# Both layers' new orders joined: padding added to the bias on GpSimd, layer one's blocks spread anew, and ten of twelve z and gate pairs of layer two held in two parts

## The chip, the cores and the metric

The kernel runs on one Trainium2 chip with all 8 of its cores. Each core computes 128 rows of the output: it runs the whole program on a window of 1024 rows of which its own are the last tile (with padding where the window begins ahead of the sequence), so that no core waits for another. The metric is the time of one execution in microseconds of device time, that of the slowest core. Engines are named as in the profile: PE is TensorE (matmuls), PEld its weight loads, DVE is VectorE, ACT is ScalarE, POOL is GpSimd and SP the engine whose queue issues the DMAs.

## What is computed

A trunk of two layers ("layer one" and "layer two" here, indices 0 and 1 in the code) over a sequence of 1024 rows of width 1024. Mixer A is chunked attention with a bias by relative distance, mixer B a grouped sliding window with rotary positions and an attention sink. Cut to what matters:

```python
for l in range(DEPTH):                                   # DEPTH = 2
    h = rmsnorm(x, norm_g[l])
    qa, ka, va, za, qb, kb, vb, zb, ga, gb = split(h @ w_in[l])
    ya = chunked_relbias_attention(qa, ka, va, rel_bias[l])   # 8 heads, band of 9 chunks of 64
    ya = (ya * silu(za)) @ w_a_out[l]
    yb = sliding_window_sink_gqa(rope(qb), rope(kb), vb, sinks[l])  # 8 heads on 2, band of 2 chunks
    yb = (yb * silu(zb)) @ w_b_out[l]
    x = x + (sigmoid(ga) * ya + sigmoid(gb) * yb) @ w_out[l]
return rmsnorm(x, final_g)
# in attention A: scores = q.k / 8 + bias(distance); positions ahead of the sequence are masked out
```

## The kernel before

The work of a layer is a list of units and a list of pieces. A **unit** is the attention of one head (or head pair) for one tile of 128 rows: `qk` on PE (scores), `maxes` on DVE (adds the bias, row maximum), `exps` on ACT, `recips` on DVE, `probs` on POOL (scales by the inverse sum), `tr` on PE (transposes the probabilities), `p_hi` on ACT and `p_lo` on DVE (the transposed block as a high and a low half in fp32r), `av` on PE. Layer one has 40 units of kind A (8 heads by 5 tiles; 8 of them see 4 tiles of keys, 32 see 5) and 20 of kind B; layer two, of which only the last tile of rows is needed, has 8 and 4.

A **piece** is a part of the input projection: 8 matmul steps over the 1024 rows of a weight block, or a multiple. Weight blocks of 128 columns come by DMA from SP's queue into one of a few slots. PE works in fp32r with three products (`mm3`, L822 to L825: high by high, high by low, low by high), so each block needs a high half (a rounded copy, L722 on POOL or L1132 on ACT) and a low half (raw minus high, L728 on POOL or L1421 on DVE). In layer two the z and gate blocks (zA, zB, gA, gB) and the QA and QB blocks are **whole** instead: PE multiplies the raw fp32 blocks, in pairs (L868).

Every engine runs its own instructions in order. The order is written as steps: at step s PE does `qk` of unit s, then the pieces that a table (`FILL`) puts into s, then `tr` of unit s-2 and `av` of unit s-3. A piece with a rotation or a tanh is staged: DVE writes it to the buffer `rc` (L1480 to L1491 rotates, L1503 finishes z) and PE turns it by a transposition (`turn`, L886). In layer two the turns of z and QA stand ahead of the fill pieces of the next step, those of rotated blocks behind them. `SPLIT_AT` gives the step at which a block is split into halves, `SPLIT_ORDER` and `split_done` what PE waits for (`lo_pool`, `lo_dve`).

In POOL's step stand the sinks of unit s+1 (L770, a copy into the scores of a B unit that waits for the transposition of the unit that had the buffer), the splits of layer two, `probs` of unit s, `corners` (masks the bias of the next head) and the splits of layer one. In DVE's step stand the sums of unit s-4 (`y_add`, L1554), `maxes` and `recips` of s, evacuations and rotations of the piece before, `p_lo` of s-2, the gating, and the splits.

Masked positions ahead of the sequence are added on PE: in each A unit two matmuls of a ones matrix with the row `pad_bc` (L913), 384 and 128 columns wide (only the first with four keys), accumulate into the scores.

## Time and profile before

| | |
|---|---|
| median of 3 runs | 788.67 us (787.66 to 789.01) |
| the profiled execution | 791.5 us |
| its span, slowest core | 789.7 us (cores 782.8 to 789.7) |
| PE busy | 760.2 us, 96% |
| DVE, ACT, POOL busy | 390.7, 290.4, 294.7 us |
| layer one's steps | up to about 375 us |
| layer two's steps 6 to 15 | 695.4 to 753.5 us |

The span is that of the traced instructions; the execution's time is a little more. All times of the rows below are of this one execution. Shares of busy time are means over stages with different limits.

### The profile page before, as it was taken

The page shows a single profiled execution, that of the slowest core. Times are in us where ns is not written, and L with a number is a line of the kernel's source. Part 1 is how long each engine was busy: PE and PEld are TensorE (multiplying, and loading weights), DVE is VectorE, ACT ScalarE, POOL GpSimd, SP SyncE. Part 2 cuts the span into 40 slices and gives each one's busy share as a digit, 9 for nine tenths or more (in the row PEclk, how much of TensorE's full clock was granted, in tenths as well). Part 3 has the DMA queues.
Part 4 walks back from the last instruction along what each step waited for, and adds up shares of the span by engine and source line. Part 5 has one row for each costly group of instructions (what it writes and reads, how often), then busy time and mean ns, then how long its engine had stood idle before and what let it go on. Part 6 is the DMA issues. An engine that isn't in the chain of part 4 may idle for free.

```text
span 789.7 us, 12781 instructions; the slowest of 8 cores (782.8 to 789.7 us)
## 1 busy us (share of the span) xinstructions
PE 760.2 (96%) x5004; PEld 724.1 (92%) x5004; DVE 390.7 (49%) x983; ACT 290.4 (37%) x696; POOL 294.7 (37%) x278
## 2 busy tenths in 40 slices
PE   8899999899999799998999999999999999989996
PEld 7899999899999799998999999999888889978985
DVE  4864675645577787777511111112146245463432
ACT  4624664544555455555311011111312234443302
POOL 1404551331541555768455442381660032111100
PEclk9999999999999999999999999999999999999998
DMA  8334215111201131112122220323723063745760
GB/s 257 93 85 163 90 44 146 58 30 38 76 6 50 54 108 35 58 52 72 54 60 74 81 81 27 117 72 94 252 107 84 21 212 114 246 158 207 267 240 27
DMA packets 25117, 81.15 MB, mean 103 GB/s; under 512 B 3777, under 2 KB 3777, under 8 KB 25058
## 3 DMA queue, kind: packets, MB, share of 16 engines
q1 hardware_dynamic: 25058, 80.34, 31.4%
q8 instruction: 40, 0.66, 0.3%
q14 instruction: 19, 0.16, 0.1%
HBM read 79.76 MB, written 5.82 MB: 108 GB/s over the span
## 4 chain that ended last, share of the span: by engine, by line
PE 85%; DVE 7%; ACT 2%; POOL 2%; issue 2%; DMA 1%; DVEq 0%; ACTq 0%; POOLq 0%
PE acc L823 20%; PE acc L825 20%; PE acc L824 20%; PE acc L868 5%; PE acc L955 3%; PE acc L940 3%; PE acc L1100 2%; PE acc L1089 2%; PE acc L915 2%; PE acc L910 2%; DMA w_raw<-weights 1%; PE acc L928 1%; PE acc L961 1%; PE acc L944 1%; POOL w_lo L728 1%
## 5 line engine op out<-in xcount | busy, mean ns | idle before, releaser
L823 PE MATMUL acc<-hTb,w_hi 128*128 128x320 f32 x576 | 179.6, 312 | 1.9 <-POOL w_lo L728 1.2
L825 PE MATMUL acc<-hTb,w_lo 128*128 128x320 f32 x576 | 179.4, 312 | 0.0
L824 PE MATMUL acc<-hTb,w_hi 128*128 128x320 f32 x576 | 179.3, 311 | 0.0
L728 POOL TENSOR_TENSOR w_lo<-w_raw,w_hi 128x1024 fp32r<-128x1024 f32 x59 | 142.0, 2407 | 4.9
L722 POOL TENSOR_SCALAR w_hi<-w_raw 128x1024 fp32r<-128x1024 f32 x59 | 67.8, 1149 | 138.2 <-DMA w_raw<-weights 134.8
L823 PEld LDWEIGHTS acc<-hTb,w_hi 128*128 128x128 f32 x576 | 109.5, 190 | 2.5 <-POOL w_lo L728 1.4
L824 PEld LDWEIGHTS acc<-hTb,w_hi 128*128 128x128 f32 x576 | 109.4, 190 | 0.0
L825 PEld LDWEIGHTS acc<-hTb,w_lo 128*128 128x128 f32 x576 | 109.3, 190 | 0.0
L777 POOL TENSOR_SCALAR s<-s,small 128x640 f32<-128x640 f32 (+1 forms) x48 | 37.6, 782 | 164.3 <-DVE small L1531 164.3
L823 PE MATMUL acc<-w_hi,hTb 128*128 128x256 f32 (+1 forms) x256 | 77.5, 303 | 1.2 <-DVE hTb L1414 0.6
L825 PE MATMUL acc<-w_hi,hTb 128*128 128x256 f32 (+1 forms) x256 | 76.7, 300 | 0.0
L824 PE MATMUL acc<-w_lo,hTb 128*128 128x256 f32 (+1 forms) x256 | 76.6, 299 | 0.0
L1543 DVE TENSOR_TENSOR pt<-acc,pt 128x384 fp32r<-128x384 f32 (+2 forms) x88 | 41.0, 504 | 53.5 <-ACT pt L1240 53.2
L1223 ACT ACTIVATE s<-s,small 128x640 f32<-128x640 f32 (+1 forms) x48 | 39.0, 812 | 68.6 <-DVE small L1514 68.5
L1635 DVE SCALAR_TENSOR_TENSOR merged<-gate,acc 128x640 f32<-128x640 f32 x8 | 6.6, 821 | 107.8 <-PE acc L825 107.8
L1240 ACT ACTIVATE pt<-acc 128x384 fp32r<-128x384 f32 (+2 forms) x88 | 35.4, 450 | 49.4 <-PE acc L940 49.2
L823 PEld LDWEIGHTS acc<-w_hi,hTb 128*128 128x128 f32 x256 | 48.9, 191 | 3.2 <-issue 1.1
L825 PEld LDWEIGHTS acc<-w_hi,hTb 128*128 128x128 f32 x256 | 48.8, 191 | 1.6
L824 PEld LDWEIGHTS acc<-w_lo,hTb 128*128 128x128 f32 x256 | 48.8, 191 | 1.5
L868 PE MATMUL acc<-w_raw,h 128*128 128x256 f32 x192 | 43.1, 379 | 0.0
L1308 ACT ACTIVATE gate<-acc 128x640 f32<-128x640 f32 x16 | 11.3, 706 | 84.0 <-PE acc L825 84.0
L1228 ACT ACTIVATE s<-s,small 128x257 f32<-128x257 f32 x48 | 24.1, 505 | 46.6 <-DVE small L1521 46.6
(215 smaller groups left out, 1618.2 us busy)
## 6 DMA issues: line engine op xcount, KB each, us to landing
w_raw<-weights SPq DMA_DIRECT2D x96, 512.0 KB, 4.6
wy_raw<-weights SPq DMA_DIRECT2D x12, 512.0 KB, 5.2
bias<-bias_dram SPq DMA_DIRECT2D x16, 320.0 KB, 4.8
xt<-x SPq DMA_DIRECT2D x8, 512.0 KB, 11.5
bias_dram<-ext_dram SPq DMA_DIRECT2D x1, 2560.0 KB
xr<-x SPq DMA_DIRECT2D x5, 512.0 KB, 9.5
wo_raw<-weights SPq DMA_DIRECT2D x4, 512.0 KB, 9.9
wx_raw<-weights SPq DMA_DIRECT2D x4, 512.0 KB, 9.0
```

The lines of the kernel that those rows point to most:

```text
L722: pool.tensor_scalar(hi, raw, 1.0, 1.0, ALU.mult, ALU.mult).then_inc(hi_pool, 1)
L728: pool.tensor_tensor(lo, raw, hi.bitcast(F32), ALU.subtract).then_inc(lo_pool, 1)
L777: pool.tensor_scalar(s, s, rinv[:, i, 0:1], 1.0, ALU.mult, ALU.mult).then_inc(pr_done, 1)
L823: pe.matmul(dst, stat[0], mov[0], start=first, stop=False)
L824: pe.matmul(dst, stat[0], mov[1], start=False, stop=False)
L825: return pe.matmul(dst, stat[1], mov[0], start=False, stop=last)
L868: mm = pe.matmul(bank(n)[:, 0:256], h7[:, k, :], whole_pair(x.blocks[0], k), start=k == 0, stop=k == KC - 1)
L940: mm = pe.transpose(tr_bank(g)[:, j * P:j * P + P], s_of(t)[:, a:a + P], ident[:, :])
L1223: act.activation(s, s, ACT.Exp, bias=nmax[:, i, 0:1], scale=-1.0, accum_out=esum[:, i, 0:1]).then_inc(ex_done, 1)
L1228: ins = act.activation(s, s, ACT.Exp, bias=nmax[:, i, u:u + 1], scale=-1.0, accum_out=esum[:, i, u:u + 1])
L1240: act.activation(dst, src, copy).then_inc(ph_done, 1)
L1543: dve.tensor_tensor(lo, src, hi.bitcast(F32), ALU.subtract).then_inc(pl_done, 1)
```

## The change

It has four parts.

1. **Padding.** The two matmuls L913 of each A unit go, in both layers. Instead POOL makes `bm` = bias + padding for the unit of the next step (`with_pad`, one addition of 128 by 640, or 512), at the head of its step; `maxes` reads `bm` and waits for it. There are two buffers of `bm` a layer; the bias keeps two buffers where it had three, layer one's scores three where they had four.
2. **Layer one's order.** K1 and Q1 are spread over steps 0 to 8 (were 0 to 7); K3 fills steps 18 to 20, of which 18 and 19 had nothing; QB1 takes 38 to 43 (38 and 39 had nothing) and the z pieces 44 to 61. Blocks 6 to 13 are split by ACT (high) and POOL (low, a step later; vB's low half on DVE). The buffers `rc` and `rs` are double.
3. **Layer two's pairs.** Ten of the twelve pairs of z and gate blocks (all but gA2, gA3 and zB2, zB3) are **parted**: 24 matmuls of 256 columns with high and low halves in place of the whole fp32 product. Two steps ahead ACT writes the high halves into free columns of `hTb`; one step ahead POOL writes the low half of the even block and DVE that of the odd one (into `w_lo`, or `w_hi` for blocks that land in `wy_raw`), each at the end of its step.
4. **Order in layer two's steps.** PE's turns come behind the first piece of a step; POOL's sinks behind `probs`. In the stage after layer one two waits of PE are moved to the place where they are needed.

```diff
-spread(0, k_pieces(0, 1) + q_pieces(1), 0, 7, KC - 1)
+spread(0, k_pieces(0, 1) + q_pieces(1), 0, 8, KC - 1)
...
-spread(0, k_pieces(0, 3) + v_pieces(0, 1, [4, 5, 6, 7]) + q_pieces(3), 20, 27)
+spread(0, k_pieces(0, 3), 18, 20)
+spread(0, q_pieces(3, [0]), 21, 21)
+spread(0, v_pieces(0, 1, [4, 5, 6, 7]), 22, 25)
+spread(0, q_pieces(3, [1]), 26, 27)
...
-spread(0, qb_pieces(0, 1), 40, 44)
-spread(0, z_pieces(), 45, 61)
+spread(0, qb_pieces(0, 1), 38, 43)
+spread(0, z_pieces(), 44, 61)
...
-for n, s in ((6, 1), (7, 3), (8, 7), (9, 9), (10, 15), (11, 20), (12, 26), (13, 27), (14, 29), (15, 31), (16, 37), (17, 38),
+for n, s in ((6, 3), (8, 6), (9, 10), (7, 13), (10, 15), (11, 19), (12, 26), (13, 26), (14, 29), (15, 31), (16, 35), (17, 36),
...
+IN_A = range(EARLY, 14)
+LOW_AT = [{}, {}]
+for s, some in SPLIT_AT[0].items():
+    for n in some:
+        LOW_AT[0].setdefault(s + (n in IN_A), []).append(n)
 LATE1 = W[1, "ab", 0]
...
+PARTED = [w for i, n in enumerate(ZG) if i not in (3, 6) for w in PIECES[n].blocks]
...
-    return n >= NW and BLOCKS[1][n - NW][0] not in ("vA", "kA", "kB", "vB")
+    return n >= NW and n not in PARTED and BLOCKS[1][n - NW][0] not in ("vA", "kA", "kB", "vB")
...
+    LOW_AT[1].setdefault(max(FIRST_USE[n] - 2, -2) + (n in PARTED), []).append(n)
...
-BIAS_BUFS = 3
+BIAS_BUFS = 2
...
-        rc = [at("rc0", [P, 512], F32, 80), at("rc1", [P, 256], F32, 100)]
-        rs = [at("rs0", [P, 512], F32, 82), at("rs1", [P, 256], F32, 186.5)]
+        rc = [[at(f"rc0{i}", [P, 512], F32, 80 + 4 * i) for i in range(2)], [at("rc1", [P, 256], F32, 100)]]
+        rs = [[at(f"rs0{i}", [P, 512], F32, 82 + 4 * i) for i in range(2)], [at("rs1", [P, 256], F32, 186.5)]]
...
-            return "act" if n <= 1 or n in OUT0_LATE or (n >= BEFORE1 and n % 2) else "pool"
+            return "act" if n <= 1 or n in PARTED or n in IN_A or n in OUT0_LATE or (n >= BEFORE1 and n % 2) else "pool"
...
-            return "dve" if n <= 1 or (n >= BEFORE1 and n % 2) else "pool"
-
...
+            if n in PARTED:
+                lo = w_lo[:, s:s + 2, k, :] if s < SLOTS else w_hi[:, s - SLOTS - 8:s - SLOTS - 6, k, :]
+                return [hTb[FIRST_USE[n] % 2][:, k, 256:512].rearrange("p (b c) -> p b c", b=2), lo]
...
+            def with_pad(t):
+
+                w, k0 = len(t.keys) * P, t.keys[0] * P
+                pool.wait_ge(bias_set, head(t) + 1)
+                wait(pool, mx_done, t.g - 1)
+                pool.tensor_tensor(bm_of(t)[:, 0:w], bias[head(t) % BIAS_BUFS][:, SW - w:SW], pad_f[:, k0:k0 + w],
+                                   ALU.add).then_inc(bm_done, 1)
 
...
-                    for t in units[FIRST_B[l]:]:
-                        if t.i == s + 1:
-                            sinks_of(t)
+                    if 0 <= s + 1 < FIRST_B[l]:
+                        with_pad(units[s + 1])
                     if l == 1:
                         for n in SPLIT_AT[l].get(s, ()):
-                            split(n)
+                            if n not in PARTED:
+                                split(n)
                     if 0 <= s < len(units):
                         probs(units[s])
+                    if FIRST_B[l] <= s + 1 < len(units):
+                        sinks_of(units[s + 1])
                     for h in range(l * HEADS + BIAS_BUFS, (l + 1) * HEADS):
-                        if first_of_head(h).i == s + (2, 1)[l]:
+                        if first_of_head(h).i == s + 2:
                             corners(h)
+                    if l == 1:
+                        for n in LOW_AT[l].get(s, ()):
+                            if n in PARTED:
+                                split_lo(n)
                     if l == 0:
                         for n in SPLIT_AT[l].get(s, ()):
-                            split(n)
+                            split_hi(n)
+                        for n in LOW_AT[l].get(s, ()):
+                            split_lo(n)
...
-                    own, k0 = (len(t.keys) - 1) * P, (t.keys[0] - KT[t.l][0]) * P
-                    for a, b in ((0, 384), (384, own + P)):
...
+                    w, k0 = len(t.keys) * P, (t.keys[0] - KT[t.l][0]) * P
+                    for a, b in ((0, 384), (384, w)):
                         dst = scores_psum(t)[:, a:b]
                         pe.matmul(dst, q[:, 0, :], k[:, k0 + a:k0 + b], start=True, stop=False)
-                        if a < own:
-                            end = min(b, own)
-                            pe.matmul(scores_psum(t)[:, a:end], ones[:, :], pad_bc[:, t.keys[0] * P + a:t.keys[0] * P + end],
-                                      start=False, stop=False)
                         mm = pe.matmul(dst, q[:, 1, :], k[:, k0 + a:k0 + b], start=False, stop=True)
                     mm.then_inc(qk_done, 1)
                     return
...
-                    if l == 1:
-                        for n in staged_at(l, s - 1):
-                            if n not in ROPE_NO:
-                                turn(n)
-                    for n, first, end in FILL[l].get(s, ()):
-                        piece(n, first, end)
-                    if l == 1:
-                        for n in staged_at(l, s - 1):
-                            if n in ROPE_NO:
-                                turn(n)
+                    for i, (n, first, end) in enumerate(FILL[l].get(s, [(None, 0, 0)])):
+                        if n is not None:
+                            piece(n, first, end)
+                        if i == 0 and l == 1:
+                            for m in staged_at(l, s - 1):
+                                turn(m)
                     if 0 <= s - LAG_T < len(units):
...
+                    if n in PARTED:
+                        of = [PIECES[m] for m in ZG if FIRST_USE[n] - 2 == ENDS[m] and PIECES[m].blocks[0] in PARTED]
+                        act.wait_ge(pj_done, (of[0].n if of else PN[1, "KV", 0, 6]) + 1)
...
-                wait(dve, rt_ps, STAGE_NO[n] - 1)
+                wait(dve, rt_ps, STAGE_NO[n] - len(rc[x.l]))
...
-                    dve.wait_ge(bias_set, head(t) + 1)
-                    dve.tensor_tensor_reduce(s_of(t)[:, 0:w], scores_psum(t), bias[head(t) % BIAS_BUFS][:, SW - w:SW],
+                    dve.wait_ge(bm_done, bm_no(t))
+                    dve.tensor_tensor_reduce(s_of(t)[:, 0:w], scores_psum(t), bm_of(t)[:, 0:w],
...
-                    for n in SPLIT_AT[l].get(s, ()):
+                    for n in LOW_AT[l].get(s, ()):
                         split_lo(n)
```

How the instructions stand now, at three places. First DVE in layer two, the end of step 5 and the start of step 6 (`pt` is `p_lo`'s target, `h_f` that of `y_add`, the ISA row is `maxes`). Before:

```order
L1543 TENSOR_TENSOR pt_106<-acc,pt_106 128x3x128 [waits ph_done]
L1543 TENSOR_TENSOR pt_106<-acc,pt_106 128x2x128 [waits ph_done]
L1554 TENSOR_TENSOR h_f_53<-acc,h_f_53 64x128 [waits y_half]
L1554 TENSOR_TENSOR h_f_53<-acc,h_f_53 64x128 [waits y_mid]
L1514 ISA s_113,small<-acc,bias_118 128x640 [waits bias_set,qk_done,tr_done]
L1514 ISA small 128x1
L1531 RECIPROCAL small<-small 128x1 [waits ex_done]
```

Now:

```order
L1587 TENSOR_TENSOR pt_106<-acc,pt_106 128x3x128 [waits ph_done]
L1587 TENSOR_TENSOR pt_106<-acc,pt_106 128x2x128 [waits ph_done]
L1465 TENSOR_TENSOR w_lo<-w_raw,hTb_49 128x1024 [waits hi_act]
L1598 TENSOR_TENSOR h_f_53<-acc,h_f_53 64x128 [waits y_half]
L1598 TENSOR_TENSOR h_f_53<-acc,h_f_53 64x128 [waits y_mid]
L1558 ISA s_112,small<-acc,bm_117 128x640 [waits bm_done,qk_done,tr_done]
L1558 ISA small 128x1
```

Between `p_lo` and the sums there is now the low half of zA1 (`hTb` holds the high one).

Second POOL in layer two, the steps from 6 to 9 (L770, now L811, is the sinks copy; L777 and L781, now L818 and L822, are `probs` of an A and a B unit). Before:

```order
L763 TENSOR_TENSOR bias_116<-bias_116,corner 128x2x64 [waits bias_in0]
L770 COPY s_115<-small 128x2 [waits tr_done]
L777 TENSOR_SCALAR s_114<-s_114,small 128x640 [waits ri_done]
L770 COPY s_113<-small 128x2 [waits tr_done]
L781 TENSOR_SCALAR s_115<-s_115,small 128x256 [waits ri_done]
L781 TENSOR_SCALAR s_115<-s_115,small 128x256
```

Now (L803 is `with_pad`, L762 a low half; `w_hi<-wy_raw` is one too, written into a slot of that name):

```order
L803 TENSOR_TENSOR bm_118<-bias_120,pad_f 128x640 [waits mx_done,bias_set]
L818 TENSOR_SCALAR s_112<-s_112,small 128x640 [waits ri_done]
L762 TENSOR_TENSOR w_hi<-wy_raw,hTb_50 128x1024 [waits hi_act]
L818 TENSOR_SCALAR s_113<-s_113,small 128x640 [waits ri_done]
L811 COPY s_114<-small 128x2 [waits tr_done]
L762 TENSOR_TENSOR w_hi<-wy_raw,hTb_49 128x1024 [waits hi_act]
L822 TENSOR_SCALAR s_114<-s_114,small 128x256 [waits ri_done]
L822 TENSOR_SCALAR s_114<-s_114,small 128x256
```

The sinks copy stood ahead of `probs` of the step and now stands behind it, and a low half follows behind both in each step.

Third PE in layer two, step 7: the unit's `qk`, the piece and the turn, and `tr` behind them. Before:

```order
L910 MATMUL acc<-k_85,q_st 128x384 [waits mx_done]
L913 MATMUL acc<-pad_bc,ones 128x384
L915 MATMUL acc<-k_85,q_st 128x384
L910 MATMUL acc<-k_85,q_st 128x256
L913 MATMUL acc<-pad_bc,ones 128x128
L915 MATMUL acc<-k_85,q_st 128x256
L886 MATMUL acc<-ident,rc_120 128x128 [waits rope_o]
L886 MATMUL acc<-ident,rc_120 128x128
L868 MATMUL acc<-wy_raw,h_144 128x256 [waits h7_set,pj_out,w_in17,w_in16]
L868 MATMUL acc<-wy_raw,h_144 128x256 x7
L940 MATMUL acc<-ident,s_115 128x128 [waits pl_done,pr_done]
L940 MATMUL acc<-ident,s_115 128x128 x2
```

Now, the unit and the start of the piece, and further down the piece's end:

```order
L959 MATMUL acc<-k_85,q_st 128x384 [waits mx_done]
L960 MATMUL acc<-k_85,q_st 128x384
L959 MATMUL acc<-k_85,q_st 128x256
L960 MATMUL acc<-k_85,q_st 128x256
L872 MATMUL acc<-hTb_50,hTb_49 128x256 [waits pj_out,lo_dve,lo_pool]
L873 MATMUL acc<-w_hi,hTb_49 128x256
L874 MATMUL acc<-hTb_50 128x256
```

```order
L874 MATMUL acc<-hTb_50 128x256
L935 MATMUL acc<-ident,rc_123 128x128 [waits rope_o]
L935 MATMUL acc<-ident,rc_123 128x128
L984 MATMUL acc<-ident,s_114 128x128 [waits pl_done,pr_done]
L984 MATMUL acc<-ident,s_114 128x128 x2
```

The two matmuls of `pad_bc` are gone; the piece is 24 matmuls in place of 8 whole ones (of two blocks each), waits for low halves of DVE and POOL where it waited for two DMAs, and the turn has moved behind it.

## Rows read from the trace of the kernel before

**Rows 1.** The page's busy times: us, share of the span, instructions of each engine.
```profile
PE 760.2 (96%) x5004; PEld 724.1 (92%) x5004; DVE 390.7 (49%) x983; ACT 290.4 (37%) x696; POOL 294.7 (37%) x278
```

**Rows 2.** PE's waits: line, releaser, us in total, times, longest.
```profile
PE acc L886 <- DVE rc L1491: 4.5, 4, 2.7
PE acc L823 <- POOL w_lo L728: 3.3, 3, 1.6
...
PE acc L886 <- DVE rc L1503: 1.9, 1, 1.9
PE acc L940 <- DVE pt L1543: 1.9, 1, 1.9
```

**Rows 3.** Windows: length, busy us (instructions) by engine, granted clock, DMA share, GB/s.
```profile
150.00:163.00 13.00, 10.90 (x61) 9.87 (x60) 8.91 (x25) 7.13 (x18) 3.34 (x5) 0.87 0.21 66
...
695.40:753.50 58.10, 56.16 (x303) 49.90 (x301) 27.03 (x89) 22.57 (x67) 7.58 (x17) 0.97 0.63 212
```

**Rows 4.** Timeline of PE in a layer-one unit: start, us, instruction.
```profile
85.72 0.34 PE L913 MATMUL acc<-pad_bc,ones 128*128 128x384 f32 x1
85.90 0.34 PE L915 MATMUL acc<-k,q 128*128 128x384 f32 x1
...
86.19 0.22 PE L913 MATMUL acc<-pad_bc,ones 128*128 128x128 f32 x1
86.25 0.33 PE L915 MATMUL acc<-k,q 128*128 128x256 f32 x1
```

**Rows 5.** Instruction groups by form: busy us, mean ns, idle before.
```profile
L728 POOL TENSOR_TENSOR w_lo<-w_raw,w_hi 128x1024 fp32r<-128x1024 f32 x59 | 142.0, 2407 | 4.9
...
L1421 DVE TENSOR_TENSOR w_lo<-w_raw,w_hi 128x1024 fp32r<-128x1024 f32 x5 | 7.4, 1497 | 0.6 <-ACT w_hi L1132 0.4
```

**Rows 6.** Chain of waits, 190 to 210 us: start, us, what.
```profile
194.71 4.55 DMA w_raw<-weights
...
204.77 2.37 POOL w_lo L728
```

**Rows 7.** Chain of waits in layer two: two whole pairs.
```profile
703.79 5.15 PE acc L868 x16
...
719.30 3.46 PE acc L868 x16
```

**Rows 8.** Timeline of PE in a V piece of layer one.
```profile
190.11 0.28 PE L824 MATMUL acc<-w_lo,hTb 128*128 128x256 f32 x1
190.23 0.28 PE L825 MATMUL acc<-w_hi,hTb 128*128 128x256 f32 x1
```

**Rows 9.** Timeline of all engines, layer two, step 9 to 10.
```profile
722.59 0.71 PE L940 MATMUL acc<-ident,s 128*128 128x128 f32 x5
...
723.37 0.19 POOL L770 COPY s<-small 128x2 f32<-128x2 f32 x1 [4.21 <-PE acc L940]
...
723.70 0.89 DVE L1543 TENSOR_TENSOR pt<-acc,pt 128x384 fp32r<-128x384 f32 x2
...
724.42 0.60 PE L868 MATMUL acc<-w_raw,h 128*128 128x256 f32 x2
```

**Rows 10.** Timeline of POOL and DVE, low halves together and alone.
```profile
658.68 2.40 POOL L728 TENSOR_TENSOR w_lo<-w_raw,w_hi 128x1024 fp32r<-128x1024 f32 x1
...
660.65 1.51 DVE L1421 TENSOR_TENSOR w_lo<-w_raw,w_hi 128x1024 fp32r<-128x1024 f32 x1
...
668.58 1.23 DVE L1421 TENSOR_TENSOR w_lo<-w_raw,w_hi 128x1024 fp32r<-128x1024 f32 x1
```

**Rows 11.** Chain of waits in layer two, last steps.
```profile
745.41 0.44 PE acc L944 x4
...
746.33 3.46 PE acc L868 x16
```

**Rows 12.** Timeline in layer two, PE entering step 6, DVE in step 5.
```profile
695.43 0.38 PE L868 MATMUL acc<-w_raw,h 128*128 128x256 f32 x1
...
698.07 0.88 DVE L1543 TENSOR_TENSOR pt<-acc,pt 128x384 fp32r<-128x384 f32 x2
```

More of the change, by code:

```diff
@@ L56 @@
 TAB_STEPS = 17
-MASK_STEPS = 13
+MASK_STEPS = 12
 PI2 = (6.25, 135 / 2 ** 12, 237 / 2 ** 20)
@@ L155, in k_pieces, with q_pieces @@
     return [add_piece(l, "K", p, i, [("kA", p)], [None]) for i in parts or range(3 if l == 0 else 2)]
-def q_pieces(p):
-    return [add_piece(0, "Q", p, i, [("qA", p)], [None]) for i in range(2)]
+def q_pieces(p, parts=(0, 1)):
+    return [add_piece(0, "Q", p, i, [("qA", p)], [None]) for i in parts]
 def kv_pieces(l):
@@ L449, in hi_engine @@
         def hi_engine(n):
-            return "act" if n <= 1 or n in OUT0_LATE or (n >= BEFORE1 and n % 2) else "pool"
+            return "act" if n <= 1 or n in PARTED or n in IN_A or n in OUT0_LATE or (n >= BEFORE1 and n % 2) else "pool"
         def lo_engine(n):
-            return "dve" if n <= 1 or (n >= BEFORE1 and n % 2) else "pool"
-        SPLIT_ORDER = [n for n in range(BEFORE1) if not whole(n)] + [n for s in sorted(SPLIT_AT[1]) for n in SPLIT_AT[1][s]]
+            return "dve" if n <= 1 or n == W[0, "vB", 0] or (n >= BEFORE1 and n % 2) else "pool"
+        SPLIT_ORDER = [*range(EARLY), *(n for s in sorted(SPLIT_AT[0]) for n in SPLIT_AT[0][s]),
+                       *(n for n in range(LATE0, BEFORE1) if not whole(n))] + [n for s in sorted(SPLIT_AT[1]) for n in SPLIT_AT[1][s]]
         NTH = {n: i for i, n in enumerate(SPLIT_ORDER)}
@@ L526, in turned, with rotated @@
             return bank(n).rearrange("p (b s) -> p b s", b=2)
+        def rotated(n):
+            l = PIECES[n].l
+            return [v[l][(ROPE_NO[n] if l == 0 else 0) % len(v[l])] for v in (rc, rs)]
         def rows_of(u):
@@ L886, in turn @@
                         mm = pe.transpose(turned(n)[:, cb, j * P:j * P + P],
-                                          rc[x.l][:, j * wide + cb * P:j * wide + cb * P + P], ident[:, :])
+                                          rotated(n)[0][:, j * wide + cb * P:j * wide + cb * P + P], ident[:, :])
                 mm.then_inc(rt_ps, 1)
@@ L917, in qk @@
                     return
-                if t.m == QT[t.l][0] and t.p % 2 == 0:
-                    half = t.p // 2
-                    last = PN[t.l, "QB", half, 2 if t.l == 0 else 0]
-                    pe.wait_ge(pj_out, max(OUT_NO[last], OUT_NO[PN[t.l, "KV", 0, 6]]))
+                if t.p % 2 == 0 and (t.l == 1 or t.m % 2):
+                    of = PN[t.l, "QB", t.p // 2, (t.m - NA) // 2 if t.l == 0 else 0]
+                    pe.wait_ge(pj_out, max(OUT_NO[of], OUT_NO[PN[t.l, "KV", 0, 6]]))
                 wait(pe, mx_done, t.g if t.i == FIRST_B[t.l] else t.g - 1)
@@ L995, in gates_and_branches @@
                         n = W[0, name, i]
+                        if i == 0 and br == 1:
+                            pe.wait_ge(pj_out, max(v for n, v in OUT_NO.items() if PIECES[n].l == 0))
                         pe.wait_ge(*split_done(n))
@@ L1474, in rope @@
                 dve.wait_ge(pj_done, n + 1)
-                wait(dve, rt_ps, STAGE_NO[n] - 1)
+                wait(dve, rt_ps, STAGE_NO[n] - len(rc[x.l]))
                 if x.kind == "KV":
                     dve.wait_ge(vb_hi, KV_NO[n])
-                both = [v[x.l][:, 0:nt * wide * HALF] for v in (rc, rs)]
+                both = [v[:, 0:nt * wide * HALF] for v in rotated(n)]
                 for dst, tb in zip(both, (cos_t, sin_t)):
```

40 lines of the change are left out of this document (24 added, 16 removed).

## The prediction

> **What bounds the kernel now.** I read the page first: of the span of 789.7 us TensorE (PE) works in 96%, VectorE (DVE) in 49%, GpSimd (POOL) in 37% [rows 1]. So a matmul that goes is worth its own length, and work put on POOL or DVE is free as long as PE does not come to wait for it. Second, the list of PE's waits: turns that wait for a rotated block (4.5 us in 4 waits), blocks whose low half POOL hasn't finished (3.3 us in 3), one transposition behind DVE's low half (1.9 us) [rows 2]. Third, the table by stage: from 150 to 163 us PE works 10.90 of 13.00 us at a mean granted clock of 0.87, which is where steps 18 and 19 of layer one have nothing to fill with; from 695.4 to 753.5, steps 6 to 15 of layer two, PE is busy 56.16 of 58.10 us, while DVE has 27.03 and POOL only 7.58 [rows 3]. The last row is the tempting one: POOL and DVE look free there. But a busy share is not a place in a queue, and what matters below is where in its queue each engine gets the new work.
>
> **The bias matmuls.** In a unit with five keys the first of them starts at 85.72 and the next matmul at 85.90, the second at 86.19 and the next at 86.25 [rows 4]: 0.18 + 0.06 = 0.24 us a unit (0.18 where there are four keys and only the wide one stands). Layer one has 32 units of the first kind and 8 of the second: 32 x 0.24 + 8 x 0.18 = 9.1 us. In layer two it would be 8 x 0.24 = 1.9 us, but from 697 us on DVE sets the pace there (below), so I take 0.6 (bounds 0 and 1.9). In their place POOL adds padding to bias for 48 units. No such instruction is in the trace; the nearest is POOL's low half, two inputs over 1024 columns in 2407 ns [rows 5], so 640 columns are about 1.5 us as an estimate. That is 48 x 1.5 = 72 us on an engine with 295 us of work; it is issued a step ahead of the unit's maximum, so I cost it at 0. The cover is PE's work of the step that lies between; if it went, each late one would cost up to 1.5 us. The bias now has two buffers and not three, but a buffer comes free with POOL's sum, a step before the maximum did it, so that a load still has nearly two steps: 0 as well. The waits moved in the stage after layer one are for work long done: 0.
>
> **Layer one's new order.** Steps 18 and 19 get a K block: the wait of 1.9 us goes [rows 2], and so does the stretch at 1.2 GHz that follows it. Of the stage's 13.00 us at 0.87 some 13.00 x 0.13 = 1.7 are clock [rows 3]; together 3.6 us. The second rc/rs buffer should take part of the 4.5 us of turns (one wait alone is 2.7); I take 3.0, bounds 0 and 6 (with the clock that comes back). Against that stand splits that now end close to their use: two low halves on POOL, of vA3 and qA3, come about 0.7 us late by my tally of their queue: +1.4. The kB/vB pair is worse. Before, its DMA went out at 194.71, took 4.55, and POOL's last low half ended at 207.14 [rows 6], which is the longest of the waits for it, 1.6 us [rows 2]. In the new order the V piece that frees the slot ends at step 25, and the matmuls that stand between it and the first use of the new block come to about 8.9 us, against 4.6 of DMA, ACT's high part, POOL's probs and its sum ahead of the low part, 2.4 for that, and what ACT and DVE have ahead in their queues: a stall of 3.3 to 4.5, so +2.2 on the 1.6. Sum for layer one: -9.1 - 3.6 - 3.0 + 1.4 + 2.2 = -12.1 us, bounds -7 (stalls as long as the queues allow, no turn saved) and -18 (none of the stalls, all of the turns with their clock).
>
> **The parted pairs.** A whole pair takes PE 3.46 us [rows 7]. A pair in parts is 24 matmuls of 256 columns, as layer one's V pieces have them: these follow each other by 0.12 us [rows 8], so 24 x 0.12 = 2.9 us, and ten pairs save 10 x 0.58 = 5.8 us of PE.
>
> **What they cost.** Each pair needs two high halves (on ACT, which is not near its limit) and two low ones, one on POOL (2407 ns), one on DVE (1497 ns on average) [rows 5]. The order shows where DVE's stands: behind the low half of pt, p_lo, of the same step. That instruction cannot run before PE has done the transposition of its step, and the low half is wanted by PE's first piece of the next. So a chain that was not there now closes inside each step. In the step from 9 to 10, PE's transposition starts at 722.59, DVE's p_lo (behind ACT's copy) starts at 723.70 and ends at 724.59, two us after the transposition's start; PE meanwhile goes through av and the next qk and is at the next piece at 724.42, only 1.83 us after [rows 9]. With 1.23 us of DVE's low half behind p_lo [rows 10] the piece can start no earlier than 3.25 us after the transposition, 1.4 later than now.
>
> And it will not be 1.23. POOL's low half is let go by the sinks copy, which stands ahead of it and waits for the same transposition (0.19 us at 723.37 [rows 9]): it starts about 0.9 us after the transposition and ends at 3.3. Where DVE's low half met POOL's in the trace, it began at 660.65 in the middle of POOL's 658.68 + 2.40 and took 1.51; alone, at 668.58, 1.23. The first ended 1.08 after POOL's end, as if it had only started then [rows 10]. The Trainium skill says so as a rule (SBUF — State Buffer, section "SBUF: two separate sides"): the port pair that VectorE and GpSimd share is an exclusive lock for a whole instruction, which a VectorE operation with two SBUF inputs needs against a GpSimd one that reads SBUF, and the loser blocks fully. The pair of rows agrees; by the rule DVE waits out all that is left of POOL's, without it the two would run side by side. I go by the rows: 3.3 + 1.08 and some handing over, 4.6 us after the transposition against 1.83 now, **+2.8 a step** (bound below 1.4). In steps 12 and 13 there is neither qk nor sinks ahead: now 0.92 from transposition to piece [rows 11], then 3.3: +2.4 each; from 11 to 12 the lock still bites, 4.6 for 0.92: +3.7.
>
> The entry: at 695.43 PE starts step 6's piece at once. After, it needs the low half behind DVE's p_lo at 698.07 + 0.88 [rows 12]: 698.95 + 1.23 = 700.2, **+4.8**. What was lost next goes: the wait for the turn of step 7 (1.9 [rows 2]), and the clock, which left that piece at 5.15 us instead of 3.46 [rows 7]. So 6 to 7 is +2.8 - 1.9 - 1.7 = -0.8. Four steps from 7 to 11 at +2.8: 11.2. Sum for layer two: 4.8 - 0.8 + 11.2 + 3.7 + 2 x 2.4 - 5.8 - 0.6 = +17.3. To this comes the clock. Of the places above where PE idles for about two us, the one in the stage from 150 us and the one just ahead of 703.79 are followed by a stretch at 1.2 GHz (half of the 2.4) [rows 3, 7]; PE would now idle for some 3 us at seven places. At 1.7 us each that is 0 to 12; I take +3, two of the seven: both known cases speak for it, but two are few. Layer two: **+20.3**, bounds +9 (no lock, no clock) and +29.
>
> **The sum.** -12.1 + 20.3 = +8.2 on the profiled execution, 791.5 us, whose span is 789.7: 799.7. That execution lies 2.8 above the median of 788.67, so the median should be about **797**.
>
> **Rivals.** First, *no lock*: DVE's low half runs beside POOL's in 1.23. Six steps lose 1.4 instead of 2.8 and the idle moments are too short for the clock, so layer two's loss is 20.3 - 8.4 - 3 = 9, and with layer one's 12 the median is about 786. The point where it decides is a loss of 12 us, some 1.9 a step; [rows 10] speak against it. It ends faster than before. Second, *the low halves gate nothing*: PE stays the last to arrive, the parts give 5.8 and layer one 12.1: 771. It decides where p_lo and the low half both end before PE's qk, so under 1.8 us after the transposition. For it speaks POOL's 7.58 us in that stage [rows 3]; against it the place behind p_lo. Third, *the clock*: after nearly each wait PE runs at 1.2 GHz, six more us: 804. For it speaks the piece at 703.79 [rows 7]. Fourth, *POOL's adds come late*: with the splits of a step ahead in its queue the sum for a unit misses its maximum in some 8 steps of layer one at 0.7 to 1 us and the gain there falls by 7 to about 5: 804 too. POOL's 37% [rows 1] speaks against it.
>
> **Chances.** Likeliest case 0.42, at 797, own range 790 to 804. No lock 0.22, nothing gated 0.08, clock 0.18, late adds 0.10. The range that leaves out two in ten goes from 781 to 809. What a measurement of this kernel tells from no change is about 0.2%, 1.6 us. Faster: 0.08 of the second and 0.14 of the first, 0.22; same 0.06; slower 0.72.
>
> **What would show it.** Right, if PE's list of waits has, at the line of the parted pieces, seven to nine waits of 2 to 3 us for DVE's low half (one of them at about 697), if DVE's low half takes over 2 us where POOL's runs and 1.2 where not, and if the spacing of the two key matmuls of a unit has lost 0.24 us with no wait for POOL's sum. Wrong, if the stage of steps 6 to 15 is under 65 us long (it is 58.1), or if layer one ends less than 7 or more than 18 us earlier.

## The result and the profile after

The changed kernel takes about 817 us (816.7 and 817.7) against 788.8: 1.036 of the time before (95% interval 1.0338 to 1.0388). Slower was forecast, but 797 and at most 809. In the profiled execution two cores of the second die ran at a lower clock than the rest, so all rows of after are those of core 3, on the other die, which is also the core of the rows of before.

Where the time went is read best from the starts of the units. The table counts the 72 units through (0 to 39 are layer one's A units, 40 to 59 its B units, 60 to 71 layer two's) and gives the time between first `qk` matmuls, a mean over cores 0 to 3 (worked out from each core's timeline), here for before, after, and for eight runs of the next section:

| kernel | to unit 28 | 28 to 29 | 29 to 59 | 59 to 60 | 60 to 66 | 66 to the end | span |
|---|---|---|---|---|---|---|---|
| before | 203.9 | 6.6 | 148.0 | 291.9 | 40.8 | 94.4 | 785.7 |
| after | 195.3 | 10.3 | 145.8 | 297.7 | 39.8 | 123.3 | 812.2 |
| forecast of the difference | -8.6 | +2.0 | -5.5 | 0 | -0.6 | +20.9 | +8.2 |
| measured difference | -8.6 | +3.7 | -2.2 | +5.8 | -1.0 | +28.9 | +26.5 |
| e1 all pairs whole | 195.3 | 10.1 | 145.7 | 296.9 | 39.8 | 91.9 | 779.7 |
| e5 low halves moved | 195.2 | 10.3 | 145.8 | 298.1 | 41.8 | 92.9 | 784.1 |
| e6 whole, old turns | 195.3 | 10.8 | 145.8 | 292.0 | 39.8 | 96.1 | 779.8 |
| e7 padding alone | 201.4 | 9.2 | 147.3 | 291.1 | 40.5 | 95.0 | 784.4 |
| e8 waits filled | 195.2 | 10.5 | 145.8 | 297.4 | 39.9 | 119.3 | 808.1 |
| e9 turns split | 195.4 | 10.4 | 145.7 | 291.7 | 39.9 | 92.0 | 775.1 |
| e10 V a step earlier | 195.4 | 4.6 | 147.0 | 291.2 | 39.9 | 92.0 | 770.1 |
| e11 order alone | 200.5 | 9.6 | 146.6 | 290.9 | 40.8 | 93.5 | 781.9 |

(The forecast's row spreads its terms over the stages: pads of 28 units, the K block and two late halves in the first; the kB/vB pair less a pad; pads of 11 units and the turns; and so on. "Pads" are the bias matmuls that go.)

PE's waits of after, as in [rows 2] (line, releaser, us, times, longest; L872 is a piece's first product, L935 a turn):

```profile
PE acc L872 <- issue: 32.3, 10, 7.5
PE acc L935 <- DVE rc L1535: 5.2, 8, 1.5
PE acc L1005 <- DVE yb L1598: 3.4, 5, 2.2
PE acc L872 <- DVE q_st L1508: 2.8, 1, 2.8
```

"issue" is put down where the last releaser by the profile had long been done; nine of the ten are layer two's parted pieces, the tenth the kB/vB piece. The windows that answer to [rows 3], and the one of the kB/vB wait between them:

```profile
150.00:163.00 13.00, 13.00 (x92) 12.96 (x92) 9.03 (x23) 7.45 (x18) 5.61 (x7) 1.00 0.09 28
195.00:210.00 15.00, 11.31 (x81) 11.14 (x80) 9.74 (x20) 6.02 (x15) 9.29 (x8) 0.89 0.18 57
689.00:776.00 87.00, 57.70 (x383) 54.89 (x382) 46.19 (x99) 40.99 (x88) 32.83 (x27) 0.88 0.49 165
```

Steps 18 and 19 are full at full clock. In steps 6 to 15 PE works 57.7 us, little more than before (56.16), but in 87 us and at a granted clock of 0.88. Step 7, the timeline that answers to [rows 9]:

```profile
710.17 0.71 PE L984 MATMUL acc<-ident,s 128*128 128x128 f32 x5
...
710.95 0.19 POOL L811 COPY s<-small 128x2 f32<-128x2 f32 x1 [0.46 <-PE acc L984]
711.09 2.37 POOL L762 TENSOR_TENSOR w_hi<-wy_raw,hTb 128x1024 fp32r<-128x1024 f32 x1
...
711.45 0.89 DVE L1587 TENSOR_TENSOR pt<-acc,pt 128x384 fp32r<-128x384 f32 x2 [1.86 <-ACT pt L1284]
...
712.25 2.29 DVE L1465 TENSOR_TENSOR w_hi<-wy_raw,hTb 128x1024 fp32r<-128x1024 f32 x1
...
714.64 0.36 PE L872 MATMUL acc<-hTb 128*128 128x256 f32 x1 [2.69 <-issue]
```

The chain is the forecast one: sinks copy, POOL's low half, `p_lo` at full speed beside it, DVE's low half held until POOL's ends (711.09 + 2.37 = 713.46, then 1.08), the piece 4.47 us after the transposition (forecast 4.6). At the entry, which answers to [rows 12], there is more:

```profile
690.93 2.36 POOL L762 TENSOR_TENSOR w_lo<-w_raw,hTb 128x1024 fp32r<-128x1024 f32 x1
...
691.83 1.61 DVE L1534 TENSOR_TENSOR rc<-rc,rs 128x128 f32<-128x128 f32 x1
...
693.24 1.58 POOL L803 TENSOR_TENSOR bm<-bias,pad_f 128x640 f32<-128x640 f32 x1
693.36 1.61 DVE L1535 TENSOR_TENSOR rc<-rc,rs 128x128 f32<-128x128 f32 x1
...
694.90 0.88 DVE L1587 TENSOR_TENSOR pt<-acc,pt 128x384 fp32r<-128x384 f32 x2
...
695.70 1.21 DVE L1465 TENSOR_TENSOR w_lo<-w_raw,hTb 128x1024 fp32r<-128x1024 f32 x1
...
697.01 0.55 PE L872 MATMUL acc<-hTb 128*128 128x256 f32 x1 [7.54 <-issue]
```

The two short rotations, whose group takes 285 ns before, stand behind POOL's low half and its sum one after the other and take 1.61 us each: 2.7 us that the forecast's 4.8 lacked.

### The profile page after: what moved, and what is told of

It reads as the page before. It is cut to its first block, busy times and chain, and to the rows that moved or that the text cites. A ratio compares the mean times of both kernels' runs of the same rounds, so it can differ in the third digit from the quotient of the medians.

```text
span 827.5 us, 12915 instructions; the slowest of 8 cores (810.8 to 827.5 us)
## 1 busy us (share of the span) xinstructions
PE 766.0 (93%) x4996; PEld 733.2 (89%) x4996; DVE 417.2 (50%) x994; ACT 318.5 (38%) x724; POOL 378.9 (46%) x326
## 4 chain that ended last, share of the span: by engine, by line
PE 66%; POOL 13%; issue 9%; DVE 8%; DMA 2%; ACT 2%; DVEq 0%; POOLq 0%; ACTq 0%
PE acc L872 18%; PE acc L874 17%; PE acc L873 17%; POOL bm L803 5%; POOL w_lo L762 4%; POOL s L818 3%; DMA w_raw<-weights 2%; PE acc L1141 2%; PE acc L1130 2%; PE acc L988 1%; PE acc L1005 1%; PE acc L917 1%; PE acc L885 1%; PE acc L972 1%; DVE xt L1452 1%
## 5 line engine op out<-in xcount | busy, mean ns | idle before, releaser
L872 PE MATMUL acc<-hTb,w_hi 128*128 128x320 f32 x576 | 185.3, 322 | 5.6 <-DVE q_st L1508 2.8
L873 PE MATMUL acc<-hTb,w_hi 128*128 128x320 f32 x576 | 184.6, 320 | 0.0
L874 PE MATMUL acc<-hTb,w_lo 128*128 128x320 f32 x576 | 184.4, 320 | 0.0
L762 POOL TENSOR_TENSOR w_lo<-w_raw,w_hi 128x1024 fp32r<-128x1024 f32 x58 | 142.5, 2456 | 4.3
L756 POOL TENSOR_SCALAR w_hi<-w_raw 128x1024 fp32r<-128x1024 f32 x51 | 55.7, 1092 | 145.8 <-DMA w_raw<-weights 140.2
L872 PEld LDWEIGHTS acc<-hTb,w_hi 128*128 128x128 f32 x576 | 115.9, 201 | 6.7 <-issue 4.0
L873 PEld LDWEIGHTS acc<-hTb,w_hi 128*128 128x128 f32 x576 | 115.9, 201 | 0.0
L874 PEld LDWEIGHTS acc<-hTb,w_lo 128*128 128x128 f32 x576 | 115.6, 201 | 0.0
L873 PE MATMUL acc<-w_lo,hTb 128*128 128x256 f32 (+1 forms) x304 | 92.4, 304 | 0.0
L818 POOL TENSOR_SCALAR s<-s,small 128x640 f32<-128x640 f32 (+1 forms) x48 | 37.6, 783 | 99.1 <-DVE small L1575 99.0
L872 PE MATMUL acc<-w_hi,hTb 128*128 128x256 f32 (+1 forms) x256 | 77.5, 303 | 0.3
L803 POOL TENSOR_TENSOR bm<-bias,pad_f 128x640 f32<-128x640 f32 (+1 forms) x48 | 74.9, 1562 | 0.9
L873 PEld LDWEIGHTS acc<-w_lo,hTb 128*128 128x128 f32 x304 | 60.4, 199 | 1.5
L872 PEld LDWEIGHTS acc<-w_hi,hTb 128*128 128x128 f32 x256 | 48.8, 190 | 2.1 <-issue 0.7
L822 POOL TENSOR_SCALAR s<-s,small 128x256 f32<-128x256 f32 x48 | 22.4, 479 | 59.5 <-DVE small L1575 59.3
```

The costliest lines, as they stand in the source:

```text
L756: pool.tensor_scalar(hi, raw, 1.0, 1.0, ALU.mult, ALU.mult).then_inc(hi_pool, 1)
L762: pool.tensor_tensor(lo, raw, hi.bitcast(F32), ALU.subtract).then_inc(lo_pool, 1)
L803: pool.tensor_tensor(bm_of(t)[:, 0:w], bias[head(t) % BIAS_BUFS][:, SW - w:SW], pad_f[:, k0:k0 + w], ALU.add).then_inc(bm_done, 1)
L818: pool.tensor_scalar(s, s, rinv[:, i, 0:1], 1.0, ALU.mult, ALU.mult).then_inc(pr_done, 1)
L822: ins = pool.tensor_scalar(s, s, rinv[:, i, u:u + 1], 1.0, ALU.mult, ALU.mult)
L872: pe.matmul(dst, stat[0], mov[0], start=first, stop=False)
```

## The experiments

All start from the changed kernel unless said otherwise.

**e1, all pairs whole.**
```diff
-PARTED = [w for i, n in enumerate(ZG) if i not in (3, 6) for w in PIECES[n].blocks]
+PARTED = []
```


> All pairs of layer two whole again; the rest of the change stays (padding on GpSimd, layer one's order, the turns behind the first piece). Theory 'place' (the low halves at the end of DVE's and POOL's step hold PE up): steps 6 to 15 come back to about 60 us from 87, the time to 787 to 791, with what the rest brings and costs in it (layer one -7, the stretch between the layers +6). Rival 'padding or turns': the additions on GpSimd and the moved turns hold the steps up, so steps 6 to 15 stay above 70 us and the time above 800.

0.9958 of before (0.9944 to 0.9971), about 785 us. Steps 6 to 15 are back (91.9 us to the end for 123.3, before 94.4). So all of the loss in these steps is the parted pairs', and the rest of the change gains 0.4%. At their pieces PE has no wait at all.

**e2, both low halves at the head of their step; e3, POOL's alone; e4, DVE's alone.**
```diff
+for n in LOW_AT[l].get(s, ()):            # DVE (e2, e4), and away from its step's end
+    if n in PARTED:
+        split_lo(n)
 if 0 <= s - LAG_Y < len(units):
     y_add(units[s - LAG_Y], 0)
...
+for n in LOW_AT[l].get(s, ()):            # POOL (e2, e3), and away from its step's end
+    if n in PARTED:
+        split_lo(n)
 if 0 <= s + 1 < FIRST_B[l]:
     with_pad(units[s + 1])
```


> The parted pairs stay, but both low halves stand at the head of their step on their engine (DVE ahead of the sums, POOL ahead of the padding's addition), not at its end. Theory 'place': PE waits at none of the ten pieces for more than 0.5 us, the pieces take 2.9 us, steps 6 to 15 take 54 to 58 us and the time is 781 to 787. Rival 'too much work for the engines or too late a high half': the waits stay above 1.5 us at most pieces and the time above 800.

> Only POOL's low half moves to the head of its step; DVE's stays behind the low half of pt. Theory 'place and lock': DVE's low half then takes 1.2 us and not 2.3, the waits of the five steps with a B unit or a turn fall from 2.8 to about 1.5 us, those of steps 12 to 14 stay at 2.5; the time falls by 7 to 15 us to 802 to 810 (the more of it the fewer stretches at 1.2 GHz). Rival 'the lock alone': nearly all of the loss goes, 790 or less. Rival 'no lock': no change within 2 us.

> Only DVE's low half moves to the head of its step; POOL's stays behind probs and the sinks copy. Theory 'place': PE now waits for POOL's low half, which ends about 3.3 us after the transposition, so the waits of the five steps fall to about 1.5 us, while those of steps 12 to 14, where no sinks copy holds POOL up, go to 0.5 or less; the wait of 7.7 us at step 6 falls to under 3; the time is 795 to 803. Rival 'POOL is not in the way': no waits are left, 787 or less.

e3 went as expected: 806.7 us (one run, so no interval). With POOL's half out of the way DVE's takes 1.21 us, and the piece comes 3.39 us after the transposition (forecast without lock: 3.25), in core 0's timeline:

```profile
709.76 0.71 PE L984 MATMUL acc<-ident,s 128*128 128x128 f32 x5
...
711.84 1.21 DVE L1465 TENSOR_TENSOR w_hi<-wy_raw,hTb 128x1024 fp32r<-128x1024 f32 x1
...
713.15 0.36 PE L872 MATMUL acc<-hTb 128*128 128x256 f32 x1 [1.61 <-issue]
```

e2 and e4 missed, both about as slow as the change: e2's spans on cores 0 to 3 are 810.8 us on average for the change's 812.2 (its shortest execution took 812.7 us), e4 is at 1.0351 (1.0334 to 1.0368). In e2 the wait is gone from all pieces but one (0.9 us) and has moved on:

```profile
PE acc L1005 <- DVE h_f L1598: 12.7, 4, 5.3
PE acc L999 <- issue: 8.4, 4, 3.9
```

(This list is core 3's.) `av` (L999, L1005) waits for the sums of the unit before it, and these stand behind the low half, here in core 0's timeline:

```profile
705.44 2.35 POOL L762 TENSOR_TENSOR w_hi<-wy_raw,hTb 128x1024 fp32r<-128x1024 f32 x1 [2.22 <-ACT hTb L1176]
706.34 2.53 DVE L1465 TENSOR_TENSOR w_hi<-wy_raw,hTb 128x1024 fp32r<-128x1024 f32 x1 [1.28 <-ACT hTb L1176]
708.90 0.62 DVE L1598 TENSOR_TENSOR h_f<-acc,h_f 64x128 f32<-64x128 f32 x2
709.63 0.59 PE L999 MATMUL acc<-pt,v_st 128*128 128x256 f32 x3 [3.91 <-issue]
```

DVE waits there for ACT's high half, then for POOL. In e4 the pieces wait for POOL's half instead (18.3 us in 7 waits). Neither end of DVE's step is free.

**e5, DVE's low half between maxima and reciprocals, POOL's at the head.**
```diff
     maxes(units[s])
+    for n in LOW_AT[l].get(s, ()):
+        if n in PARTED:
+            split_lo(n)
     recips(units[s])
```


> The parted pairs stay; POOL's low half stands at the head of its step, DVE's between the maxima and the reciprocals, where DVE waits for ACT's exponentials anyway. The two runs before it showed that at the end of DVE's step its low half holds up the next piece, and at the head the sums, for which av waits. Theory 'DVE's step has one gap': no waits above 1 us at pieces or at av, steps 6 to 15 at 56 to 62 us, time 781 to 789. Rival 'parts don't fit this stage at any place' (the lock and the late high halves push the wait on to the transposition or to av): steps 6 to 15 above 68 us, time above 794.

0.9988 (0.9973 to 1.0004): 787 us: of the 32 us that parting costs in the change (817 for e1's 785) all but two are gone by the place alone. Six waits of up to 1.5 us stay at the pieces, and ahead of step 6 there is one of 2.7 us for a turn, whose two rotations now stand behind POOL's low half and sum (2.16 and 1.61 us). It is no faster than whole pairs (e1, 785), though a parted piece takes 0.5 us less (2.94 us against 3.45 for a whole pair, both in the changed kernel's trace).

**e6, whole pairs and the old order of turns; e9, QA's turns as before, the others as in the change.**
```diff
+for m in staged_at(l, s - 1):          # layer two
+    if PIECES[m].kind == "QA": turn(m)
 piece(...)                             # the step's first
 for m in staged_at(l, s - 1):
-    turn(m)
+    if PIECES[m].kind != "QA": turn(m)
```


> All pairs whole, and the turns of z and QA ahead of the first fill piece again, as before the change; padding on GpSimd and layer one's order stay. Theory 'the moved turn holds the first K pieces of layer two': the wait of 3 us for q_st ahead of the second K piece goes back to about 1.4, the stretch between the layers gets 2 to 4 us shorter, the time falls from 785 to 781 to 783. Rival: the wait of 2 us for the turn in step 7 comes back as well and takes the gain, 784 to 786.

> All pairs whole; the two turns of QA stand ahead of the first fill piece as before the change, all other turns of layer two behind it as in the changed kernel. Theory 'each turn has its own place': the wait of 3 us for q_st in the first K pieces goes to 1.4 as in the run with the old turns, and the wait of 2 us for the turn in step 7 stays away as in the run with the new ones; time 778 to 781. Rival: the two don't add, 781 to 785.

e6 is at 0.9915 (0.9900 to 0.9930), 781.9. The stretch from unit 59 to 60 falls from 296.9 to 292.0, as before the change, but the wait for the turn of step 7 is back (2.2 us, and 96.1 us to the end for 91.9). e9 has both: 0.9860 (0.9827 to 0.9893), 778.5. So the moved turn cost 5 us. The row in the changed kernel shows a wait of 2.8 us and, behind it, a slow product (0.60 us; in e9 the first product of such a piece takes 0.41):

```profile
639.41 0.60 PE L872 MATMUL acc<-hTb,w_hi 128*128 128x320 f32 x1 [2.79 <-DVE q_st L1508]
```

The turn of QA stands behind 24 products of a K piece there. The next K piece writes into the PSUM bank that held the turn's result, so it waits until ACT and DVE have copied that out (`q_st`). Core 3's mean granted clock from 632 to 642 us is 0.79 in the changed kernel and 1.00 in e9. How the 5 us divide between wait and clock was not tested.

**e7, the padding alone** (layer one's old fill table and splits, one rc buffer, old turns, whole pairs); **e11, layer one's order alone** (the kernel before with fill table, splits, double rc and finer QB waits; the bias matmuls stay).
```diff
-spread(0, k_pieces(0, 3), 18, 20)                                      # e7: back to before
...
+spread(0, k_pieces(0, 3) + v_pieces(0, 1, [4, 5, 6, 7]) + q_pieces(3), 20, 27)
...
-IN_A = range(EARLY, 14)
+IN_A = range(0)
```


> Of the change only the padding's addition on GpSimd in both layers (with its buffers): layer one's old order and splits, one rc buffer, old turns, whole pairs. Theory 'the padding is the gain of layer one': the wait of 2.05 us at steps 18 and 19 and the turns are there as before, the units lose 0.24 us each, the time is 777 to 781. Rival 'POOL can't take the sums': with splits of high and low halves both on POOL the sums come late and the time is 783 or more.

> The kernel before with layer one's new order alone (fill table, splits by ScalarE and a step apart, double rc and rs, the finer waits for QB); the bias matmuls stay on PE, layer two is as before. The padding alone gave nothing. Theory 'the order makes room on POOL for the sums, and is worth little by itself': the K block at steps 18 and 19 gives 3 to 4 us, the later kB/vB pair takes 2 to 4, time 786 to 790. Rival 'the order is the gain and the padding none': 780 to 783.

e7: 0.9997 (0.9988 to 1.0007), nothing; expected were 10 us. e11: 0.9951 (0.9931 to 0.9970), 785.8, where 786 to 790 was expected. Together (e6) 0.9915, more than the two apart. PE's waits in e7's layer one (70 to 365 us) say why the padding alone is worth so little:

```profile
PE acc L930 <- DVE rc L1534: 6.0, 5, 4.0
PE acc L979 <- DVE pt L1586: 4.0, 2, 2.2
PE acc L867 <- POOL w_lo L759: 3.2, 2, 2.7
PE acc L954 <- DVE small L1557: 1.6, 2, 1.3
```

With all lines that is 15.1 us of waits. Before, the same stretch has 9.8 (turns 4.5, low halves 2.1, `p_lo` 1.9, maxima none). So 5 of the 9.1 us that the padding was to give come back as waits, and for at least two reasons. In steps without fill (8 and 19) PE waits for `p_lo`, 4.0 us for 1.9 before; there a matmul that goes only makes the wait longer (argued from the waits, not tested by itself). And in e7 POOL makes the high halves too, so the sums come late; DVE's waits of the same stretch show it:

```profile
DVE s L1557 <- POOL bm L800: 3.4, 3, 2.4
```

Three maxima wait for a sum there, and PE's `qk` for two of them (L954, steps 4 and 6). The low half that PE waits for at step 28 (L867) comes later as well, 2.7 us for 1.6. So the rival of e7's expectation, that POOL can't take the sums, holds in part. In the changed kernel, where ACT makes the high halves of blocks 6 to 13, DVE has no such wait.

**e8, the waits filled.**
```diff
+    if x.blocks[0] in PARTED:
+        bank_free(n)
+        for _ in range(32 if FIRST_USE[x.blocks[0]] == 6 else 10):
+            pe.matmul(bank(n)[:, 0:P], ident[:, :], ident[:, :], start=True, stop=True)
```


> The changed kernel, but PE multiplies the identity by itself in the bank that the piece will overwrite, 32 times ahead of the first parted piece and 10 times ahead of each other (about 0.2 us each), before it waits for the low halves: the wait is filled with work that has no use. Theory 'the clock is a part of the loss': the granted clock stays at 2.4 GHz in steps 6 to 15 (0.97 or more for 0.88), each piece takes 2.9 us and the time falls by 6 to 10 us to 807 to 811. Rival 'the clock costs nothing that the next wait doesn't hide' (a slow piece is covered by the low halves that are late anyway): no change within 3 us.

1.0325 (1.0308 to 1.0343), some 3 us faster than the change, where the theory had 6 to 10 and the rival no change within 3. The same stretch in the changed kernel and in e8:

```profile
688.65:776.00 87.35, 58.05 (x383) 55.24 (x384) 46.19 (x99) 41.34 (x88) 32.83 (x27) 0.88 0.49 165
```
```profile
687.66:771.50 83.84, 78.25 (x628) 75.70 (x628) 47.12 (x99) 41.35 (x88) 33.80 (x27) 1.00 0.51 176
```

With the idle time filled the granted clock stays at 1.00 (2.4 GHz), and by the table the stage gets 4 us shorter. The slow clock cost more than that. On core 3 in the change four of the ten pieces run at 1.2 GHz for all or part of their length. The first goes from 697.01 to the turn at 702.27, 5.26 us; the next, at full clock, takes 2.94:

```profile
702.27 0.56 PE L935 MATMUL acc<-ident,rc 128*128 128x128 f32 x2
...
707.01 0.36 PE L872 MATMUL acc<-hTb,hTb 128*128 128x256 f32 x1 [2.46 <-issue]
...
709.95 0.38 PE L935 MATMUL acc<-ident,rc 128*128 128x128 f32 x2
```

The slow products add 6.7 us in all (6.7 to 7.7 on cores 0 to 3); in e8 every piece takes 2.94. But e8 also loses. The tenth piece had no wait in the change, and the filler (ten products, two matmuls each in the trace) holds it up by 2.0 us. The change, then e8:

```profile
771.59 0.64 PE L1005 MATMUL acc<-ptb,vb 128*128 128x256 f32 x4
772.18 0.36 PE L872 MATMUL acc<-hTb,hTb 128*128 128x256 f32 x1
```
```profile
764.99 0.64 PE L1010 MATMUL acc<-ptb,vb 128*128 128x256 f32 x4
765.47 2.40 PE L908 MATMUL acc<-ident 128*128 128x128 f32 x20
767.62 0.36 PE L872 MATMUL acc<-hTb,hTb 128*128 128x256 f32 x1
```

From transposition to piece e8 takes as long as the change to 0.1 us, save at one piece (4.4 us for 3.5). So the next wait takes up 0.9 us of the slow products on this core and no more, and the clock costs the stage some 6 us. That is an estimate from these rows, as no run has the filler without its own cost.

**e10, layer one's last V pieces a step earlier** (on e9).
```diff
-spread(0, q_pieces(3, [0]), 21, 21)
-spread(0, v_pieces(0, 1, [4, 5, 6, 7]), 22, 25)
-spread(0, q_pieces(3, [1]), 26, 27)
+spread(0, v_pieces(0, 1, [4, 5, 6, 7]), 21, 24)
+spread(0, q_pieces(3), 25, 27)              # and (12, 25), (13, 25) in SPLIT_AT
```


> As the run before it, and layer one's last four V pieces one step earlier (21 to 24, Q3 at 25 to 27), kB's and vB's high halves at step 25. Theory 'the kB/vB stall is the way from the slot's release to the low half': the wait of 3.85 us at step 28 with the slow clock behind it falls below 1 us, the time by 3 to 5 us to 774 to 777. Rival: other blocks become late by the shift, no gain.

0.9787 (0.9759 to 0.9814), 772.6 us, below the 774 to 777 expected: with e14 the fastest version here, 2.1% below before. The step of unit 28 takes 4.6 us for 10.4. In the changed kernel the two low halves of kB and vB meet, and the first products (at 199.56) wait for DVE's, which ends at 199.47:

```profile
196.04 2.34 POOL L762 TENSOR_TENSOR w_lo<-w_raw,w_hi 128x1024 fp32r<-128x1024 f32 x1
198.34 2.55 POOL L803 TENSOR_TENSOR bm<-bias,pad_f 128x640 f32<-128x640 f32 x1
```
```profile
196.25 3.22 DVE L1465 TENSOR_TENSOR w_lo<-w_raw,w_hi 128x1024 fp32r<-128x1024 f32 x1
```

In e10 they meet all the same, and DVE's is nearly as long, but it ends at 194.03, ahead of the first products (at 196.03):

```profile
190.55 2.40 POOL L761 TENSOR_TENSOR w_lo<-w_raw,w_hi 128x1024 fp32r<-128x1024 f32 x1
```
```profile
190.97 3.06 DVE L1469 TENSOR_TENSOR w_lo<-w_raw,w_hi 128x1024 fp32r<-128x1024 f32 x1
```

So it was the earlier start that took the stall away, as the theory had it, and not an end of the meeting.

**e12 and e13, e10 with the pairs parted again**: in e12 with the places of e5, in e13 with both low halves on DVE (`lo_engine` gives "dve" for `PARTED`). **e14, e10 with one rc and rs buffer** (`range(1)` for `range(2)`).

> The best version of layer one and of the turns, with the ten pairs parted again, their low halves where the fifth run had them (POOL at the head of its step, DVE between maxima and reciprocals). Theory 'in a step that waits for DVE and ACT the shorter pieces give nothing': 0 to 3 us slower than the run with whole pairs. Rival 'the parts gain once nothing else is late': 2 to 5 us faster than it.

> As the twelfth run (parted pairs, best order and turns), but DVE makes both low halves of a pair, between the maxima and the reciprocals, and POOL none. Theory 'POOL's low half locks DVE's out': DVE's low half takes 1.2 us and not 2.3, two of them 2.5 us, as long as the one took before, the waits at the pieces fall and the time is 1 to 4 us below the twelfth run's 775.9. Rival 'DVE's step is the limit and not the lock': 776 to 782.

> The tenth run with one rc and rs buffer for layer one, as before the change. Theory 'the second buffer is worth a wait of 2 to 3 us and the additions on GpSimd take it back': the longest wait for a turn grows from 1.6 to 3.5 us or more, time 774 to 777. Rival 'the second buffer gives nothing': within 1 us of 772.6.

e12: 0.9842 (0.9802 to 0.9882), 775.9, slower than whole pairs by just over the 0 to 3 us of its theory; e13: 0.9819 (0.9787 to 0.9851), 775.6, where 772 to 775 was expected; e14: 0.9786 (0.9745 to 0.9827), 772.7. e13's low halves are free of POOL's, as its group shows against e12's (the first), and nothing is won, for DVE has two of them in a row:

```profile
L1469 DVE TENSOR_TENSOR w_lo<-w_raw,hTb 128x1024 fp32r<-128x1024 f32 x6 | 14.1, 2353 | 0.7 <-ACT hTb L1180 0.7
```
```profile
L1469 DVE TENSOR_TENSOR w_lo<-w_raw,hTb 128x1024 fp32r<-128x1024 f32 x12 | 14.7, 1270 | 0.1
```

So it seems to be the time of DVE's step that decides, by lock or by length; no run tests that alone. The second rc buffer is worth nothing (e14); my theory for it fell.

## Why the prediction was wrong

The mean span of cores 0 to 3 came out 18.3 us above the forecast: 8.0 in the stage of the parted pairs, 5.8 in the stretch from unit 59 to 60, 5.0 in layer one, and -0.4 between units 60 and 66 (rounded).

**The mechanism of layer two was right, its size too small.** The chain behind `p_lo`, the lock, +2.8 a step: step 7 shows 4.47 us for 4.6, e3 takes the lock out and gets 3.39 for 3.25, e1 takes the parts out and gets all back. The stage lost 28.9 us for 20.9. PE has the nine waits that were to be seen, eight of them of 2.4 to 3.1 us. Two terms were mis-sized. The entry, "698.95 + 1.23 = 700.2", took `p_lo` to end where it did before; the lock that the same prediction used for the low half also caught the two rotations ahead of it, and PE's wait there is 7.5. And the clock, "I take +3, two of the seven": four pieces of core 3 ran slow, for 6.7 us. The two terms are 2.7 and 3.7 of the 8.0. The pairs also saved 0.5 us each and not 0.58.

**The step that failed outright is "The waits moved in the stage after layer one are for work long done: 0".** It holds for the waits, but it was taken to cover the stage, and the turns that move behind the first piece were never priced there. The order rows ahead of the prediction show them in step 7, where the move helps; in the K steps at the start of layer two the same line holds QA's turn back by a whole K piece. The stretch from unit 59 to 60 got 5.8 us longer, and e9 gets 5.2 of it back (against e1).

**Layer one gained 7.1 us to unit 59 and not 12.1.** To unit 28 the sum held to a tenth (-8.6), but its two parts do not stand by themselves: there the padding alone gives 2.5 us (e7), for 6.4 in the sum, and the order alone 3.4 (e11), for 2.2. That they add up only together was not foreseen, so the exact hit is partly luck. The kB/vB stall was forecast at 3.3 to 4.5 and is 3.7, but a slow clock follows it (0.89 in the window), 1.7 more. "The second rc/rs buffer should take part of the 4.5 us of turns", priced at 3.0, failed: of the 5.2 us of such waits 4.8 are in layer one, where before had 4.5. `av` has new waits there for the sums `yb` (1.2 us in four, the same in e11, so they come with the order). e11 has the order without the padding's sums and gains 1.4 from unit 29 to 59, with 3.3 us of waits for turns; e14 shows that the buffer gives nothing. The first rotation of a QB block, 256 columns wide, takes 1120 ns for 425. Of its four, two meet a sum of POOL's (1.68 and 1.22 us), one a low half (1.16; 1.04 in e11 too), and one meets nothing (0.43):

```profile
L1534 DVE TENSOR_TENSOR rc<-rc,rs 128x256 f32<-128x256 f32 x4 | 4.5, 1120 | 0.1
```

In the kernel before the same group (L1490) has

```profile
L1490 DVE TENSOR_TENSOR rc<-rc,rs 128x256 f32<-128x256 f32 x4 | 1.7, 425 | 0.1
```

**The padding's sums "at 0"** held for their length (1617 ns where 1.5 us was estimated), and in the change no maximum waits for them. But they are 75 us of POOL time, a rotation or low half of DVE that meets one stands still until it ends, and that was not costed. And "a matmul that goes is worth its own length" holds only where the step has fill and POOL's other work leaves room for the sums: alone the padding gave nothing (e7).

**Rivals.** No lock: refuted by the 2.29 us and by e3. Low halves gate nothing: refuted. The clock: in good part right, 6.7 us of slow products where the forecast had 3 and the rival 9. Late sums: not in the change, but in e7, for three maxima. What put the time over the range was the moved turn, the same lock at places that were not asked about, and more of the clock.
